# Expert weights freed by halves, and the last two passes of a routed expert stage in another order

## The edit

The up weights of an expert are loaded as two pieces of 1 MB. The first is loaded when the first four k-tiles of the up-projection that used the place are done (new semaphore `s_half`), the second when all eight are; TensorE waits for the first piece before its first half and for the second before its second half. `LAST_IN` is 5: at that step SyncE issues the down weights of the experts at positions 12 and 13 (eighth pass) ahead of the up weights of 14 and 15 (ninth pass). On TensorE the whole up-projection of the ninth pass comes after the down-projection of the eighth, and ScalarE and VectorE do its silu and gate after they have taken and stored the eighth's result. Several semaphores that were kept for each layer are shared by both, with waits offset by layer; that part is left out of the diff.

```diff
+LAST_IN = next(p for p in range(PASSES) if PLACE_AT[KEPT[0] - HELD] < (p + 1) * P <= STORED)
...
-            def load_up(l, j):
+            def load_half(l, j):
                 if j >= FIXED:
                     place_expert[l, j] = sp.value_load(order_i[0:1, l, j - FIXED:j - FIXED + 1], min_val=0, max_val=NE - 1)
                 s = HOME["moe", (l, j)][0]
-                sp.dma_start(held(s)[:, 0:UP], weights_of(l, j)[:, 0:UP]).then_inc(ring_full[s], 16)
+                sp.dma_start(held(s)[:, 0:UP // 2], weights_of(l, j)[:, 0:UP // 2]).then_inc(ring_half[s], 16)
+
+            def load_rest(l, j):
+                s = HOME["moe", (l, j)][0]
+                sp.dma_start(held(s)[:, UP // 2:UP], weights_of(l, j)[:, UP // 2:UP]).then_inc(ring_full[s], 16)
...
-                for p in range(PASSES):
-                    for j in finished(p):
-                        if j + HELD < NE:
-                            sp.wait_ge(s_up[l], j + 1)
-                            load_up(l, j + HELD)
-                    for j in finished(p - 1) if p > 0 else ():
+                def ups(tiles):
+                    tiles = [j for j in tiles if j + HELD < NE]
+                    for j in tiles:
+                        sp.wait_ge(s_half, l * NE + j + 1)
+                        load_half(l, j + HELD)
+                    for j in tiles:
+                        sp.wait_ge(s_up[l], j + 1)
+                        load_rest(l, j + HELD)
+
+                def downs(tiles):
+                    for j in tiles:
                         if j + HELD < NE:
                             sp.wait_ge(s_expert[l], j + 1)
                             load_down(l, j + HELD)
+
+                for p in range(PASSES):
+                    if LAST_IN == p:
+                        downs(finished(p - 1))
+                    ups(finished(p))
+                    if p > 0 and LAST_IN != p:
+                        downs(finished(p - 1))
...
             def experts_routed(l):
...
-                    if p + 1 < PASSES:
+                    if p + 1 < PASSES - 1:
                         silus(l, p + 1)
...
+                    if p == PASSES - 2:
+                        silus(l, PASSES - 1)
...
                 def up(p, tiles):
                     if 0 in tiles:
                         for e in sorted(set(block_experts(p))):
-                            pe.wait_ge(ring_full[place_of(e)], 16 * (HOME["moe", (l, e)][1] + 1))
+                            pe.wait_ge(ring_half[place_of(e)], 16 * (DOWN_TURN["moe", (l, e)] + 1))
...
                     if 4 in tiles:
+                        for e in sorted(set(block_experts(p))):
+                            pe.wait_ge(ring_full[place_of(e)], 16 * (HOME["moe", (l, e)][1] + 1))
...
-                    if KD - 1 in tiles:
-                        mm.then_inc(s_up[l], len(finished(p)))
+                    mm.then_inc(s_up[l] if KD - 1 in tiles else s_half, len(finished(p)))
...
                 for p in range(PASSES):
                     b = p % 2
-                    if p + 1 < PASSES:
+                    if p + 1 < PASSES - 1:
                         up(p + 1, range(KD // 2))
...
-                    if p + 1 < PASSES:
+                    if p + 1 < PASSES - 1:
                         up(p + 1, range(KD // 2, KD))
...
                     down(p)
+                    if p == PASSES - 2:
+                        up(PASSES - 1, range(KD // 2))
+                        up(PASSES - 1, range(KD // 2, KD))
```

More of the change, by code:

```diff
@@ L351, in build @@
         ring_down = [sem(f"ring_down{s}") for s in range(HELD)]
+        ring_half = [sem(f"ring_half{s}") for s in range(HELD)]
+        s_half = sem("first_half_done")
         full = [sem(f"bank_full{b}") for b in range(BANKS)]
@@ L379, in build @@
                                  "all_hidden_t", "all_copied", "all_down", "all_summed", "all_zeroed", "all_weight"))
-        s_turn0, s_turn1, s_copy0, s_copy1 = (layered(n) for n in (
-            "h_turned0", "h_turned1", "h_copied0", "h_copied1"))
+        s_turn0, s_turn1, s_copy0, s_copy1 = (sem(n) for n in ("h_turned0", "h_turned1", "h_copied0", "h_copied1"))
         s_up, s_silu, s_hid, s_tr, s_ht, s_y0, s_y1, s_scaled, s_sum = (layered(n) for n in (
@@ L384, in build @@
             "first_scaled", "sum_ready"))
-        s_back = [[[sem(f"y_gathered{l}_{c}_{t}") for t in range(NT)] for c in range(2)] for l in range(LAYERS)]
-        s_h = [[sem(f"h_loaded{l}_{b}") for b in range(2)] for l in range(LAYERS)]
-        s_yst = [[sem(f"y_stored{l}_{b}") for b in range(2)] for l in range(LAYERS)]
+        s_back = [[sem(f"y_gathered{c}_{t}") for t in range(NT)] for c in range(2)]
+        s_h = [sem(f"h_loaded{b}") for b in range(2)]
+        s_yst = [sem(f"y_stored{b}") for b in range(2)]
         s_chain = sem("vector_step")
@@ L396, in build, with stores @@
         TOK = [(0, 0, TP), (1, TP, T)]
+        def stores(l, b):
+            return l * len(range(b, PASSES - 1, 2))
         def held(s):
@@ L475, in load_first @@
                 wait_used(("moe", (l, j)))
-                load_up(l, j)
+                load_half(l, j)
+                load_rest(l, j)
                 load_down(l, j)
@@ L493, in load_experts @@
                 sp.wait_ge(s_order, l + 1)
-                load_up(l, FIXED)
+                load_half(l, FIXED)
+                load_rest(l, FIXED)
                 load_down(l, FIXED)
-                for p in range(PASSES):
-                    for j in finished(p):
-                        if j + HELD < NE:
-                            sp.wait_ge(s_up[l], j + 1)
-                            load_up(l, j + HELD)
-                    for j in finished(p - 1) if p > 0 else ():
+                def ups(tiles):
[8 more added lines that the diff above has]
+                    for j in tiles:
                         if j + HELD < NE:
@@ L542, in fetch @@
                 if p >= 2:
-                    pool.wait_ge(s_turn1[l], p - 1)
+                    pool.wait_ge(s_turn1, l * PASSES + p - 1)
                 pool.indirect_dma_start(h_slot[:, p % 2, :], None, h_all,
                                         bass.IndirectOffsetOnAxis(ap=table[:, l, p:p + 1], axis=0))\
-                    .then_inc(s_h[l][p % 2], 16)
+                    .then_inc(s_h[p % 2], 16)
             def gather(l):
@@ L551, in gather @@
                 for b in range(2):
-                    pool.wait_ge(s_yst[l][b], 16 * len(range(b, PASSES - 1, 2)))
+                    pool.wait_ge(s_yst[b], 16 * stores(l + 1, b))
                 for t in range(NT):
@@ L556, in gather @@
                                                 bass.IndirectOffsetOnAxis(ap=index[:, l, c, t:t + 1], axis=0))\
-                            .then_inc(s_back[l][c][t], 16)
+                            .then_inc(s_back[c][t], 16)
             for l in range(LAYERS):
@@ L709, in experts_all @@
                 for t in range(NT):
-                    act.wait_ge(s_back[l][1][t], 16)
+                    act.wait_ge(s_back[1][t], 16 * (l + 1))
                 act.wait_ge(s_scaled[l], NT)
@@ L726, in copy_h @@
             def copy_h(l, p):
-                act.wait_ge(s_turn0[l], p + 1)
-                act.activation(h_slotT[:, p % 2, 0:512], bank[2][:, :], ACT.Identity).then_inc(s_copy0[l], 1)
+                act.wait_ge(s_turn0, l * PASSES + p + 1)
+                act.activation(h_slotT[:, p % 2, 0:512], bank[2][:, :], ACT.Identity).then_inc(s_copy0, 1)
             def silus(l, p):
@@ L748, in experts_routed @@
                     if p >= 2:
-                        act.wait_ge(s_yst[l][b], 16 * (p // 2))
+                        act.wait_ge(s_yst[b], 16 * (stores(l, b) + p // 2))
                     act.activation(y_slot[:, b, 0:512], bank[4][:, :], ACT.Identity).then_inc(s_y0[l], 1)
@@ L754, in experts_routed @@
                     act.wait_ge(s_y1[l], p + 1)
-                    act.dma_start(y_slots[p * P:p * P + P, :], y_slot[:, b, :]).then_inc(s_yst[l][b], 16)
+                    act.dma_start(y_slots[p * P:p * P + P, :], y_slot[:, b, :]).then_inc(s_yst[b], 16)
+                    if p == PASSES - 2:
+                        silus(l, PASSES - 1)
                 act.wait_ge(s_weight, 2 * l + 2)
                 for t in range(NT):
-                    act.wait_ge(s_back[l][0][t], 16)
+                    act.wait_ge(s_back[0][t], 16 * (l + 1))
                     act.activation(moe_out[:, t, :], moe_out[:, t, :], ACT.Identity, scale=weight[:, l, 0, t:t + 1])\
@@ L1253, in copy_h @@
             def copy_h(l, p):
-                dve.wait_ge(s_turn1[l], p + 1)
-                dve.tensor_copy(h_slotT[:, p % 2, 512:D], bank[3][:, :]).then_inc(s_copy1[l], 1)
+                dve.wait_ge(s_turn1, l * PASSES + p + 1)
+                dve.tensor_copy(h_slotT[:, p % 2, 512:D], bank[3][:, :]).then_inc(s_copy1, 1)
             def gate(l, p):
@@ L1278, in experts_routed @@
                     if p >= 2:
```

(24 more changed lines are left out.)

## The program it belongs to

```python
def moe(h, router_w, router_b, w1, w3, w2):
    ...
    scores = jax.nn.sigmoid((t @ router_w).astype(jnp.float32))
    ...
    _, loc = lax.top_k(sel_g, TOP_K)
    e_idx = g_idx[:, None] * EXP_PER_GROUP + loc
    ...
    hid = jax.nn.silu(jnp.einsum('td,edf->tef', t, w1)) * jnp.einsum('td,edf->tef', t, w3)
    hid = hid * combine[:, :, None]
    return jnp.einsum('tef,efd->td', hid, w2).reshape(bsz, s, d)
```

## Baseline

| | |
|---|---|
| time, median of 3 runs | 747.7 us (745.49 to 749.8) |
| span of the profiled execution, the only time given of it | 746.4 us |
| TensorE busy (PE) | 665.9 us, 89% of the span |
| VectorE, ScalarE, GpSimd busy | 286.5, 158.9, 32.6 us |
| moved by DMA | 213.61 MB, mean 286 GB/s |
| largest shares of the chain that ended last | L1465 29%, L1709 (expert up) 18%, L1724 (expert down) 8% |

### One profiled run, no edit

One profiled execution on the slowest core, in us unless ns is written; L12 is line 12 of the kernel. 1 busy time (PEld: TensorE's weight loads), 2 busy tenths in 40 slices (PEclk: granted clock), 3 DMA queues, 4 the chain that ended last, 5 costly groups with the idle time before them and its releaser, 6 DMA issues.

```text
span 746.4 us, 11055 instructions
## 1 busy us (share of the span) xinstructions
PE 665.9 (89%) x4600; PEld 339.1 (45%) x4600; DVE 286.5 (38%) x635; ACT 158.9 (21%) x316; POOL 32.6 (4%) x88
## 2 busy tenths in 40 slices
PE   4699999999989867999977889999997499999784
PEld 2555555557755533333322544456654233333242
DVE  0504678366512374122100445920525721211027
ACT  2301000254421241111111430131013311111023
POOL 2000000000000001010001100000000111010030
PEclk9999999999999986999989999999999789999998
DMA  8996030769983377899996894543745788999852
GB/s 366 383 426 275 37 140 1 302 270 426 421 337 140 127 325 282 302 386 416 428 426 280 303 423 191 225 169 126 325 169 198 299 305 307 414 419 430 361 198 84
DMA packets 27555, 213.61 MB, mean 286 GB/s; under 512 B 2768, under 2 KB 6640, under 8 KB 15856
## 3 DMA queue, kind: packets, MB, share of 16 engines
q1 hardware_dynamic: 17568, 182.06, 60.2%
q0 software_dynamic: 4320, 15.73, 6.0%
q10 hardware_dynamic: 5616, 15.09, 5.1%
HBM read 199.62 MB, written 13.25 MB: 285 GB/s over the span
## 4 chain that ended last, share of the span: by engine, by line
PE 75%; DVE 12%; DMA 6%; issue 3%; ACT 2%; POOL 1%; SPq 0%; POOLq 0%; DVEq 0%; ACTq 0%
PE bank L1465 29%; PE bank L1709 18%; PE bank L1724 8%; PE bank L1804 4%; DVE work L855 3%; DMA ring<-in_ada_w 3%; PE bank L1518 2%; PE bank L1399 2%; DVE work L858 2%; DMA state<-y_slots,index 2%; PE bank L1611 2%; DVE xT L858 2%; DVE state L899 1%; PE bank L1690 1%; DMA y_slots<-work 1%
## 5 line engine op out<-in xcount | busy, mean ns | idle before, releaser
L1465 PE MATMUL bank<-state,ring 128*128 128x384 f32 x416 | 136.4, 487 | 1.2 <-ACT state L622 1.2
L1709 PE MATMUL bank<-ring,work 128*32 128x512 f32 x896 | 110.8, 639 | 7.9 <-issue 7.9
L1465 PEld LDWEIGHTS bank<-state,ring 128*128 128x128 f32 x416 | 78.2, 190 | 54.8 <-issue 2.3
L1465 PE MATMUL bank<-work,ring 128*128 128x384 f32 x256 | 83.4, 487 | 0.3 <-DVE work L855 0.3
L1465 PEld LDWEIGHTS bank<-work,ring 128*128 128x128 f32 x256 | 48.3, 190 | 34.9 <-DVE work L855 1.3
L1709 PEld LDWEIGHTS bank<-ring,work 128*32 128x32 f32 x896 | 29.2, 116 | 74.3 <-issue 74.2
L1256 DVE COPY work<-bank 128x512 f32<-128x512 f32 x18 | 12.4, 690 | 111.3 <-PE bank L1694 111.3
L1724 PE MATMUL bank<-ring,work 128*32 128x512 f32 x448 | 50.9, 595 | 2.6 <-ACT work L742 2.6
L858 DVE SCALAR_TENSOR_TENSOR work<-ring,csil,work 128x768 f32<-128x768 f32 x56 | 52.5, 1010 | 0.0
L858 DVE SCALAR_TENSOR_TENSOR xT<-bank,mod,xT 128x128 f32<-128x128 f32 x64 | 22.5, 411 | 68.2 <-PE bank L1465 67.0
L1804 PE MATMUL bank<-ring,state 128*128 128x512 f32 x96 | 41.9, 594 | 2.4 <-ACT state L622 2.4
(11 more groups left out here) (213 smaller groups left out, 716.8 us busy)
## 6 DMA issues: line engine op xcount, KB each, us to landing
ring<-in_moe SPq DMA_DIRECT2D x24, 2048.0 KB, 10.2
ring<-in_ada_w SPq DMA_DIRECT2D x12, 3072.0 KB, 15.1
ring<-in_moe SPq DMA_DIRECT2D x24, 1024.0 KB, 18.0
work<-in_ada_w SPq DMA_DIRECT2D x3, 3072.0 KB, 10.2
work<-in_moe SPq DMA_DIRECT2D x4, 2048.0 KB, 11.9
state<-in_moe SPq DMA_DIRECT2D x4, 2048.0 KB, 14.2
y_slots<-work ACTq DMA_DIRECT2D x16, 512.0 KB, 10.1
ring<-in_gm_in SPq DMA_DIRECT2D x4, 2048.0 KB, 7.6
```

Of the source, the lines that this page charges most:

```text
L1465: mm = pe.matmul(ps[:, 0:T], w[:, k, j * P:j * P + P], x[:, k, :], start=(k == 0), stop=(k == KD - 1))
L1709: mm = pe.matmul(bank[p % 2][rows, :], h_slotT[:, p % 2, k * P + BLOCK * n:k * P + BLOCK * n + BLOCK], held(place_of(e))[:, k * 512:k * 51 ...
```

## Measured

Change in run time: -1.0%.

The changed kernel takes 739.02 us (median; 738.81 to 741.31) beside 746.9 us for the kernel before; the ratio is 0.9898, 95% interval 0.9868 to 0.9928. It is faster, by 1.0%, where 730.0 us (722 to 737) was predicted.

What follows compares the result with a forecast made beforehand. It took each layer's expert stage to end through the eighth pass's down-projection, copy, store, gathers and sum. Savings of 12.3 and 11.8 us, less 6 us for a slower store, leave 18 us: 730 us, between 722 and 737.

Steps and rivals of the forecast that it cites:

- the smaller pieces start loads earlier: Expert weight loads: smaller pieces start them earlier, so the eighth pass's down weights should be in time; nothing added.
- the ninth pass's own chain: End of each expert stage: 7 us up, 3.5 down, some 3 of silu, gate and copies fit beside store and gathers.
- The stall was a wait for the load: TensorE's issue stall before the ninth pass's up-projection, read as waiting for that pass's up weights, issued long before.
- The store went out: Eighth pass's store, freed of stall and ninth up-projection: 12.3 us earlier in layer 0, 11.8 in layer 1.
- the bare copy: Copy of the hidden transposes before the eighth down-projection, no longer covered by the ninth up-projection: costs about 1.3 us.
- The store that lengthens: Eighth pass's store, now going out while the last expert weights load, takes longer: 6 us given back over both layers.

## Looking back

### Why the prediction missed

**The cause of the measured gain.** It is the halves. With the up weights in two pieces and the old order the kernel takes 741.57 us, ratio 0.9929; with the new order and whole pieces it takes 748.54 us, ratio 1.0018, no gain; with both 739.02 us, ratio 0.9898. What the order adds to the halves, 0.3%, is inside the intervals and not shown. With two pieces the stalls of 3.74 and 4.18 us ahead of the ninth up-projection are gone (0 with the halves alone, 0.26 and 0 with both), and with them the low clock that made its first half 6.29 and 5.34 us instead of 3.6. The traces show two reasons. The first reload goes out earlier, with the change at 291.86 instead of 298.24 us (1.8 us of it because the products before it were done sooner), at a time when the DMA engines are not full (share 0.78 in 290 to 320 us, 0.89 with the change; 1.00 and 1.01 from 320 to 380 us); with the halves alone the last of the ninth pass's up weights landed 3.1 and 1.0 us earlier within the stage. And TensorE begins on the first pieces, with the halves alone 2.3 and 2.9 us before the last one had landed, with the change 3.8 and 3.0 us (385.15 to 388.97 and 691.70 to 694.72). Where the changed kernel was made to wait for both pieces, ahead of a ninth up-projection over four of its eight k-tiles, it stalled 3.93 and 2.40 us again. No run prices the two reasons apart. The prediction said that the smaller pieces start loads earlier and added nothing for it; of the wait by pieces it did not speak. That is where the gain was.

The Trainium skill, page "Perfetto Trace Analysis", section "DMA Optimizations", says that splitting a transfer may let the task end sooner if the DMA engines are generally idle. The trace agrees for the first 30 us of the stage, with the shares just given. It also shows that the engines need not be idle throughout: in the rest of the stage they are full, and there the pieces paid by letting TensorE begin on the first of them.

**The step that failed.** The prediction said that the ninth pass's own chain, about 13.5 us of up, down, silu, gate and copies, fits beside the store of the eighth pass's rows and the gathers that read all stored rows back. In layer 1 of the changed kernel that chain takes 27.8 us, from the end of the eighth down-projection (691.95 us) to the addition into the residual that ends the stage (719.76 us): up 7.05, silu, gate, transposes and a wait for the down weights 2.4, down 5.34 at a low clock, copies and a wait 2.3, the 16 products that open the sum with the ninth pass's result 7.09, the transposes up to the residual some 4 us. The opening products were left out altogether, and they stand ahead of everything that the gathers feed. On ScalarE, too, the scaling of the gathered rows stands behind the copy of the ninth pass's result.

**What it cost.** The kernel before already showed it. Its opening products started at 407.28 and 718.03 us, and from their start to the residual some 10.9 us are needed (708.84 to 719.76 in the changed kernel). So the residual could not have come before about 418.2 and 728.9 us, while it did come at 422.06 and 729.34: however early the store, only 3.9 and 0.4 us were to be had as long as the opening products start there and take the 7.09 us that they took. (With the new order alone they took 5.40 us in layer 1, and 9.2 us passed from their start to the residual; at that speed it would be 5.5 and 2.1 us.) The order alone leaves them there (407.41 and 719.65 us), since it takes the stall off the store's path but not off theirs; its residual stood at 418.22 and 728.89 us. Without the opening products that kernel took 742.11 us, 7.3 us less by the ratios (0.992 instead of 1.0018): this chain on TensorE swallowed what the earlier store brought. The halves move the opening products forward in layer 0, to 398.80 us without the new order and 403.12 with it.

**What was right.** The stall was a wait for the load, as read: in layer 0 the last piece landed at 385.7 us, and the matmuls began at 385.75. The store went out 13.5 and 11.2 us earlier within the stage, against 12.3 and 11.8 predicted (11.6 and 11.0 with the new order alone), and the bare copy cost the 1.28 us that were put down for it. The store that lengthens was seen, but too small: it gave back 4.1 and 5.7 us (10.7 instead of 6.58, 8.3 instead of 2.62), 9.8 us together where 6 were taken. That it is the weight loads that slow it is shown in layer 1: with the change but without the loads of the ninth pass's down weights it took 3.4 us (in layer 0, with a load for the next stage queued, still 11.7). But shortening it there gained nothing clear of the intervals (736.18 us), because the residual then waited 4.99 us for TensorE in layer 1.

**What stays open.** What the ninth pass's chain alone still costs in the changed kernel was not settled. In layer 0 the last gathered rows are summed by 411.6 us and the residual starts at 412.35, so there both paths end together; in layer 1 they are summed by 717.2 us and the residual waits 2.54 us for TensorE, so there that chain holds the end. The kernel that was to shorten it, with the ninth up-projection over four of eight k-tiles, had to wait for both pieces of its weights instead and took 737.62 us, not to be told from the change.

### What to carry to other kernels

Where several paths meet, write down when each arrives before pricing the change of one: its gain is at most the slack of the next, and here that slack was 3.9 and 0.4 us (5.5 and 2.1 at the speed seen best), readable from the timeline before the change. Work that is moved behind another piece of the same engine has not left the path of whoever reads its result. And when a stage in which the DMA engines are full ends in a stall on a load, look at the start of the stage for time in which they were not, and at what the reader waits for: here a buffer that is freed by halves let the loads start earlier, and a load that is awaited by halves let TensorE begin before it was complete.

### What the runs showed of the hardware

In the kernel before and the changed one a 512 KB store that goes out while weight loads are queued took 6.6 to 11.7 us, and 2.6 us with the DMA engines idle. The Trainium skill, page "DMA: Bandwidth & Descriptors", section "Queues, rings and completion order", says that each DMA engine takes the queues with work in turn, packet by packet. The trace agrees so far as the store overtakes: in layer 0 of the changed kernel it landed at 396.9 us (386.2 + 10.7), ahead of a load issued at 380.10 us that took 22.4. But the shares were far from equal: 512 KB in 8.3 us (layer 1) are 63 GB/s out of some 430, and in 692 to 696 us the loads' queue moved 187 packets and 1.38 MB, the store's 100 packets and 0.34 MB.

A short wait can cost more than its length. After two waits of 0.96 and 1.01 us on TensorE layer 1's ninth down-projection took 5.34 us (granted clock 0.72 in 701 to 707 us, so part of it at the lower of its two levels, 1.2 instead of 2.4 GHz); with 0.96 and 0.47 us ahead of it, without the loads of its weights, it took 3.64 us. Not every wait does this: with the halves alone one wait of 1.60 us stood ahead of layer 1's eighth down-projection, and it took 3.64 us.
